# A hybrid decoder trunk on one core: six adaLN modulation tiles go through ScalarE and GpSimd in the front, and the second half's values are projected during the first route

## The chip, the core and the metric

The kernel runs on one core of a Trainium2 chip. The metric is device time in microseconds of a whole execution. The median of three runs of the kernel before is 1696.7 us (1696.28 to 1697.83).

## What is computed

Two layers over 256 tokens of width 1024, all in float32. Layer 0 mixes with a dilated attention beside a pooling mixer, layer 1 with a short gated convolution. Behind each mixer stands PEER, a mixer that retrieves 16 of 16384 experts for each token and each of 8 heads. Every norm is modulated by six vectors made from the conditioning vector c. Cut to what matters:

```python
c_act = jax.nn.silu(c)
for layer in range(DEPTH):
    mod = c_act @ ada_w[layer] + ada_b[layer]          # 1024 -> 6 * 1024
    sh1, sc1, g1, sh2, sc2, g2 = jnp.split(mod, 6, axis=-1)
    h = rms_norm(x, norm_mix_g[layer]) * (1.0 + sc1) + sh1
    if layer % 2 == 0:
        q, k, v, u = jnp.split(h @ ab_w_in[e], [512, 1024, 1536], axis=-1)
        q = rms_norm(q, ab_q_gain[e]); k = rms_norm(k, ab_k_gain[e])
        y = concat([dilated_sliding_attention(q, k, v), multiscale_pool(u, ...)]) @ ab_w_out[e]
    else:
        y = short_gated_conv(h, ...)
    x = x + g1 * y
    h = rms_norm(x, norm_ffn_g[layer]) * (1.0 + sc2) + sh2
    x = x + g2 * peer_ffn(h, ...)
# peer_ffn: q = h @ w_q; scores against two sets of 128 keys; top 16 of each, top 16 of the 256 sums;
# sum over the chosen experts e of softmax_e * gelu(u_tab[e] . h) * v_tab[e]
```

## The kernel before

**Tokens and visits.** The 256 tokens are two chunks of 128. A chunk in a layer is a visit, four in all (v = 2 * layer + chunk). A visit's PEER needs 128 * 8 * 16 expert rows, and the kernel fetches them with 128 gathers: each is one indirect DMA by GpSimd (L552) that brings 128 rows of 8 KB (u and v of one expert side by side), 1.05 MB, into one slot of `ring`, which has nine. VectorE takes the dot products with a replica of the tokens (L1268), ScalarE the gelu and the weighted selection matrix (L1022, L1028), TensorE adds the v halves into two PSUM banks (L838). A slot is free again when TensorE has summed it. `wg` (L572, GpSimd) makes the weights of 16 gathers at a time.

**Routing.** For each head: `query` (weights `w_q` through `wring`, L783), `key` (L797), three `route` steps and `pick` on VectorE (top 16s), and `relay` (L808), which hands the indices and gates to `ids` and `gs`. The first gather can only be issued when `relay(0,0)` has been read. `hrep` (L821) makes the four replicas of a chunk's tokens.

**Weights.** All other weights stream from SP's queue through three slots of `wring`, 1.05 MB each, in the order in which they are used: a slot's next load waits for its use (L494). The eight loads of `w_in` go to places of their own, four in `hrep`, four in the ring's slots 0 to 3, ahead of the gathers.

**Modulation.** `ada` has 12 tiles of 512 columns for each layer, each two loads ("halves") of 1.05 MB. Tile 2*part+half belongs to part sh1, sc1, g1, sh2, sc2, g2. Before, tiles go one of two ways. `modpart` on TensorE (L600, eight matmuls of 512 columns with the silu of c as a 32-wide operand), copied to `modsum` by ScalarE (L876). Or `dmod` on VectorE (L1086, L1088): multiply-adds of 512 columns with a column of silu, straight from the slot. Either way `mod` (L615/L617 for g1 and g2, else L621) sums over the partitions on TensorE, and VectorE (L1103) or ScalarE (L889) reads the result. VectorE has tiles 4 to 9 of layer 0; TensorE has 0 to 3 of layer 0 in the opening, and all others during the gathers.

**The order.** One list, `order`, holds every stage, and each engine runs its share of it strictly in that order. The front (everything ahead of the first gather) is written out by hand: opening (norm, tiles 0 to 3), then `in(i, c)` (L649: q, k, v, u for i = 0 to 3, chunk c), q and k norm, attention and pooling of chunk 0, output projection, residual, second norm, first queries and route. The second chunk's `in` is computed there too, among it `in(2,1)`, its values; its attention comes later. Behind the front, stages are dealt to positions among the 512 gathers by `lane`. PSUM banks are fixed by stage (`fills`): T0 and T1 serve the transposes, queries, `hrep` and layer 1's `mod`.

The transient tiles of the front (`qk`, `sq`, `utok`, `poolm`, `dT`) lie in ring slots 5 to 8. So the fourth gather is followed by a wait for the pooling of chunk 1 and its q and k transposes (L545 to L547).

## Time and profile before

| | |
|---|---|
| median of the runs | 1696.7 us |
| the profiled execution | 1693.97 us, span 1692.2 |
| busy, share of the span | TensorE 70%, VectorE 62%, GpSimd 36%, ScalarE 28% |
| moved by DMA | 667.87 MB, of it 536.90 by the gathers |
| mean rate over the span | 395 GB/s |
| granted TensorE clock, mean | 0.788 of full |

The span runs from the first to the last instruction. Engines are PE (TensorE matmul), PEld (its weight loads), DVE (VectorE), ACT (ScalarE), POOL (GpSimd), SP (the queue of the streamed weights). In the rows `out<-in` are tiles by name, `xN` the number of instructions, and in square brackets stands the idle time before an instruction with what ended it. The clock is the share of full TensorE speed that was granted.

### The profile page before, as it was taken

How to read it: one execution, taken by the hardware profiler on the slowest of the kernel's cores; microseconds unless marked ns; L12 is line 12 of the kernel's file. 1: busy time of each engine (PE TensorE's matmuls, PEld its weight loads, DVE VectorE, ACT ScalarE, POOL GpSimd, SP SyncE). 2: the span in 40 equal slices, each digit the busy share in tenths (PEclk: the TensorE clock that was granted, in tenths of full speed). 3: DMA queues.
4: the chain of work that ended last, by engine and by line, in shares of the span. 5: the costliest groups of instructions: out<-in, count | busy, mean ns of one | idle time of the engine just before them, and what ended most of it. 6: DMA issues, size and time to landing. Idle time of an engine off the chain costs nothing.

```text
span 1692.2 us, 19596 instructions
## 1 busy us (share of the span) xinstructions
PE 1176.9 (70%) x6696; PEld 483.0 (29%) x6696; DVE 1057.1 (62%) x2444; ACT 475.1 (28%) x1499; POOL 609.5 (36%) x548
## 2 busy tenths in 40 slices
PE   6986686767757677677757688776676766655565
PEld 2545331222313224333213256322222211100100
DVE  2553667665455575666676674676467777777744
ACT  1302533222223232222233321232233322332221
POOL 0000334544223434334344432344344544444441
PEclk8998787779868868877878799987787766677766
DMA  9754989999999999999999999999999999999995
GB/s 383 284 196 142 395 315 422 421 421 421 421 421 421 420 421 420 420 418 420 421 421 421 417 420 418 410 394 422 422 421 421 421 422 420 419 421 421 422 420 231
DMA packets 92856, 667.87 MB, mean 395 GB/s; under 512 B 10428, under 2 KB 10940, under 8 KB 11860
## 3 DMA queue, kind: packets, MB, share of 16 engines
q0 software_dynamic: 73728, 536.90, 76.7%
q1 hardware_dynamic: 19028, 129.71, 19.1%
q8 instruction: 53, 0.87, 0.2%
q14 instruction: 47, 0.39, 0.1%
HBM read 665.52 MB, written 1.05 MB: 394 GB/s over the span
## 4 chain that ended last, share of the span: by engine, by line
DMA 39%; PE 32%; DVE 15%; issue 6%; ACT 5%; POOL 1%; ACTq 0%; DVEq 0%; POOLq 0%; SPq 0%
DMA t_ring<-in_uv,t_ids 36%; PE p_t L783 6%; PE p_a L838 5%; DVE t_ring L1268 5%; PE p_b L838 4%; PE p_a L765 3%; PE p_b L649 2%; PE p_a L649 2%; ACT L1022 1%; PE p_b L765 1%; DMA t_wring<-in_w_conv 1%; POOL t_ring L552 1%; ACT t_wt L1028 1%; PE p_t L821 1%; PE p_a L746 1%
## 5 line engine op out<-in xcount | busy, mean ns | idle before, releaser
L552 POOL DMA_INDIRECT t_ring<-in_uv,t_ids x512 | 573.4, 1120 | 1054.1 <-PE p_a L838 473.1
L1268 DVE CUSTOM_DVE_ANT_0 t_ring<-t_ring,t_hrep 128x1024 f32<-128x1024 f32 x512 | 629.6, 1247 | 436.5 <-DMA t_ring<-in_uv,t_ids 274.5
L838 PE MATMUL p_b<-t_ring,t_wt 128*32 128x512 f32 x1024 | 347.7, 847 | 236.1 <-ACT t_wt L1028 234.2
L838 PE MATMUL p_a<-t_ring,t_wt 128*32 128x512 f32 x1024 | 318.7, 767 | 219.6 <-ACT t_wt L1028 218.6
L1022 ACT ACTIVATE t_gel<-t_dots 128x1 f32<-128x1 f32 x512 | 102.7, 201 | 637.0 <-DVE t_dots L1268 629.0
L1028 ACT ACTIVATE t_wt<-t_wg,t_gel 128x32 f32<-128x32 f32 x512 | 164.5, 321 | 104.9 <-PE p_a L838 34.7
L838 PEld LDWEIGHTS p_b<-t_ring,t_wt 128*32 128x32 f32 x1024 | 42.5, 125 | 483.4 <-ACT t_wt L1028 479.8
L838 PEld LDWEIGHTS p_a<-t_ring,t_wt 128*32 128x32 f32 x1024 | 41.8, 120 | 402.1 <-ACT t_wt L1028 386.3
L783 PE MATMUL p_t<-t_hT,t_wring 128*128 128x128 f32 (+1 forms) x768 | 126.1, 326 | 3.5 <-ACT t_hT L905 2.3
L783 PEld LDWEIGHTS p_t<-t_hT,t_wring 128*128 128x128 f32 x768 | 113.4, 203 | 31.7 <-issue 23.3
L1022 ACT ACT_TABLE_LOAD x35 | 44.9, 1283 | 55.0 <-DVE t_dots L1268 54.8
L765 PE MATMUL p_b<-t_hT,t_wring 128*128 128x128 f32 x384 | 45.7, 280 | 4.5 <-DMA t_wring<-in_w_conv 4.1
L765 PEld LDWEIGHTS p_a<-t_hT,t_wring 128*128 128x128 f32 x384 | 47.0, 206 | 5.8 <-issue 5.8
L765 PE MATMUL p_a<-t_hT,t_wring 128*128 128x128 f32 x384 | 47.7, 290 | 0.0
L1213 DVE MAX8 t_v<-t_S 128x8 f32<-128x128 f32 x64 | 18.7, 292 | 46.0 <-ACT t_S L988 45.9
L765 PEld LDWEIGHTS p_b<-t_hT,t_wring 128*128 128x128 f32 x384 | 44.2, 195 | 9.5 <-issue 7.5
L821 PE MATMUL p_t<-t_ident,t_hT 128*32 128x128 f32 x1024 | 41.8, 293 | 2.1 <-issue 2.1
L1268 DVE DVE_READ_ACCUMULATOR2_ANT t_dots<- 128x1 f32 x512 | 42.0, 82 | 0.0
L995 ACT ACT_TABLE_LOAD x30 | 38.5, 1283 | 0.5
L821 PEld LDWEIGHTS p_t<-t_ident,t_hT 128*32 128x32 f32 x1024 | 34.4, 116 | 12.6 <-issue 10.8
L600 PE MATMUL p_t<-t_wring,t_silu 128*32 128x512 f32 x160 | 33.2, 726 | 5.6 <-DMA t_wring<-in_ada 5.6
L572 POOL TENSOR_TENSOR t_wg<-t_ident,t_gs 128x512 f32<-128x512 f32 x32 | 35.9, 1122 | 0.7
(170 smaller groups left out, 1032.8 us busy)
## 6 DMA issues: line engine op xcount, KB each, us to landing
t_wring<-in_ada SPq DMA_DIRECT2D x48, 1024.0 KB, 9.5
t_wring<-in_w_q SPq DMA_DIRECT2D x24, 1024.0 KB, 10.7
t_wring<-in_w_conv SPq DMA_DIRECT2D x24, 1024.0 KB, 11.0
t_wring<-in_w_out SPq DMA_DIRECT2D x16, 1024.0 KB, 8.8
t_ring<-in_uv,t_ids POOLq DMA_INDIRECT x512, 18.1
t_hrep<-in_w_in SPq DMA_DIRECT2D x4, 1024.0 KB, 11.5
t_ring<-in_w_in SPq DMA_DIRECT2D x4, 1024.0 KB, 23.1
t_x<-in_x SPq DMA_DIRECT2D x1, 1024.0 KB, 7.5
```

The source lines that it names most:

```text
L552: nc.gpsimd.indirect_dma_start(out=ring[:, u % RING, :], out_offset=None, in_=a[f"uv{v // CHUNKS}"], in_offset=bass.IndirectOffsetOnAxis(a ...
L572: nc.gpsimd.tensor_tensor(wg[:, n % 2, :, :], ident4[:, :].unsqueeze(1).to_broadcast([P, PK, BLK]), gs[:, v % CHUNKS, PK * h:PK * h + PK]. ...
L600: last = nc.tensor.matmul(bank[32 * q:32 * q + 32, :], silu32[:, 4 * half + q, :], w[:, q, :], start=half == 0, stop=half == 1, tile_posit ...
L649: last = nc.tensor.matmul(bank[:, :], hT[:, kk, c * P:(c + 1) * P], w[:, k, :], start=kk == 0, stop=kk == KC - 1)
L765: last = nc.tensor.matmul(bank[:, at_:at_ + P], w[:, j, k, :], hT[:, k, c * P:(c + 1) * P], start=k == 0, stop=k == KC - 1)
L783: last = nc.tensor.matmul(bank[:, s * n:(s + 1) * n], w[:, s, k, :], hT[:, k, 0:T] if both else hT[:, k, c * P:(c + 1) * P], start=k == 0, ...
L821: last = nc.tensor.matmul(bank[BLK * s:BLK * s + BLK, j * P:(j + 1) * P], hT[:, 4 * half + j, t:t + BLK], ident[:, :], start=True, stop=Tr ...
L838: last = nc.tensor.matmul(bank[BLK * b:BLK * b + BLK, :], wt[:, n % 2, s, :], ring[:, u % RING, D + half * NT:D + (half + 1) * NT], start= ...
L995: nc.scalar.activation(egate[:, n % 2, :], egate[:, n % 2, :], ACT.Exp, accum_out=gsum[:, n % 2:n % 2 + 1]).then_inc(gexp, 1)
L1022: nc.scalar.activation(gel[:, n % 2, :], dots[:, n % 2, :], ACT.Gelu).then_inc(gelued, 1)
L1028: last = nc.scalar.activation(wt[:, n % 2, s, :], wg[:, (PH * v + u // PK) % 2, u % PK, :], ACT.Copy, scale=gel[:, n % 2, s:s + 1])
L1268: last = nc.vector.tensor_tensor_reduce(out=ring[:, u % RING, 0:D], in0=ring[:, u % RING, 0:D], in1=hrep[:, v % CHUNKS, u % QUAD, :], scal ...
```

## The change

1. Tiles 0 and 1 of layer 0 go to VectorE (`dmod`) in the opening; tiles 2 and 3 stay on TensorE.
2. Six tiles (`POOL_TILES`: 10 and 11 of layer 0; 2, 3, 0, 1 of layer 1) leave TensorE and the gather stage. Each is loaded by GpSimd's own queue in four pieces of 0.52 MB (`load_piece`) into two buffers in ring slot 4. ScalarE multiplies a piece in place by silu (two activations of 512 columns), GpSimd adds it to the tile's sum (one addition for a tile's first piece, otherwise two) and then issues the load of the piece after next. The 24 `pmod` steps are dealt into the front, one behind every second stage. GpSimd starts behind `mod(0,3)`.
3. The sums lie in `wg`, ring slot 5 and `grow`. `mod(1,0)` and `mod(1,1)` follow the second norm of chunk 0 directly; `mod(1,2)`, `mod(1,3)`, `mod(0,10)` and `mod(0,11)` follow `poolout(1)`, ahead of the first gather.
4. `in(2,1)` leaves the front and stands under the first route step. `qkT(1,0)` and `qkT(1,1)` come ahead of `normT(0,1)`. The replicas `hrep(0,*)` follow the relay instead of being mixed into the route.
5. The front's tiles and `w_in` lie in other ring slots, and the first nine gathers wait for other stages.
6. `mods(1, (2, 3, 4))` starts at step 32 and not 46 of the lane.

```diff
-VECTOR_PARTS = ((0, 2), (0, 3), (0, 4))
+VECTOR_TILES = [(0, i) for i in (0, 1, 4, 5, 6, 7, 8, 9)]
+POOL_TILES = [(0, 10), (0, 11), (1, 2), (1, 3), (1, 0), (1, 1)]
+PIECES = 4
...
-            lane(mods(layer, (5,)), g0 + 20, g0 + 36)
...
-            lane(mods(layer + 1, (0, 1)), g0 + 36, g0 + 46)
-            lane(mods(layer + 1, (2, 3, 4)), g0 + 46, end)
+            lane(mods(layer + 1, (2, 3, 4)), g0 + 32, end)
...
-    d = iter([s for part in (2, 3, 4) for s in mods(0, (part,)) if s[0] == "dmod"])
-    order = [("norm", 0, 0)] + mods(0, (0, 1)) + normed(0, 0)[1:]
-    order += [("in", 0, 0), ("norm", 1, 0), next(d), ("in", 1, 0), next(d)] + normed(1, 0)[1:]
-    order += [("qknorm", 0), ("mod", 0, 4), ("in", 2, 0), next(d), ("qkT", 0, 0), ("qkT", 0, 1), next(d), ("in", 3, 0)]
-    order += [("score", 0, 0), ("mod", 0, 5), ("pool", 0), ("score", 0, 1), next(d), ("in", 0, 1), ("probT", 0, 0), next(d)]
-    order += [("poolout", 0), ("value", 0, 0), ("mod", 0, 6), ("in", 1, 1), next(d), ("probT", 0, 1), ("qknorm", 1), next(d)]
-    order += [("value", 0, 1), ("outp", 0, 0), ("mod", 0, 7), ("attout", 0), next(d), ("in", 2, 1), ("attT", 0), next(d)]
-    order += [("outp", 0, 1), ("mod", 0, 8), next(d), ("in", 3, 1), next(d), ("out", 0, 0), ("out", 0, 1), ("mod", 0, 9)]
-    order += [("outread", 0, 0), ("outread", 0, 1)] + normed(0, 1)
-    order += queries(0, [0]) + between(routing(0, [0]), queries(0, [1]) + replicas(0), 1)
-    order += [("qkT", 1, i) for i in range(2)] + [("pool", 1), ("poolout", 1)]
+    d = iter([("dmod", *tile, half) for tile in VECTOR_TILES for half in range(2)])
+    order = [next(d), ("norm", 0, 0), next(d), ("mod", 0, 0), next(d), next(d), ("modpart", 0, 2), ("mod", 0, 1)]
+    order += [("modpart", 0, 3), ("mod", 0, 2), ("mod", 0, 3)] + normed(0, 0)[1:]
+    front = [("in", 0, 0), ("norm", 1, 0), next(d), ("in", 1, 0), next(d)] + normed(1, 0)[1:]
+    front += [("qknorm", 0), ("mod", 0, 4), ("in", 2, 0), next(d), ("qkT", 0, 0), ("qkT", 0, 1), next(d), ("in", 3, 0)]
+    front += [("score", 0, 0), ("mod", 0, 5), ("pool", 0), ("score", 0, 1), next(d), ("in", 0, 1), ("probT", 0, 0), next(d)]
+    front += [("poolout", 0), ("value", 0, 0), ("mod", 0, 6), ("in", 1, 1), next(d), ("probT", 0, 1), ("qknorm", 1), next(d)]
+    front += [("value", 0, 1), ("outp", 0, 0), ("mod", 0, 7), ("attout", 0), next(d), ("in", 3, 1), ("attT", 0), next(d)]
+    front += [("outp", 0, 1), ("mod", 0, 8), next(d), next(d), ("out", 0, 0), ("out", 0, 1), ("mod", 0, 9)]
+    order += between(front, [("pmod", *tile, p) for tile in POOL_TILES for p in range(PIECES)], 2)
+    order += [("outread", 0, 0), ("outread", 0, 1), ("norm", 0, 1)] + [("mod", *tile) for tile in POOL_TILES[4:]]
+    order += [("qkT", 1, 0), ("qkT", 1, 1)] + normed(0, 1)[1:]
+    order += queries(0, [0]) + between(routing(0, [0]), [("in", 2, 1)] + queries(0, [1]), 1)
+    order += replicas(0) + [("pool", 1), ("poolout", 1)] + [("mod", *tile) for tile in POOL_TILES[2:4] + POOL_TILES[:2]]
...
-        qk = ring[:, RING - 1, :].rearrange("p (c n) -> p c n", c=CHUNKS)
-        sq = ring[:, RING - 2, 0:1024]
-        utok = ring[:, RING - 2, 1024:2048].rearrange("p (c n) -> p c n", c=CHUNKS)
-        poolm = ring[:, RING - 3, 0:1536].rearrange("p (w g t) -> p w g t", w=3, g=GROUPS)
-        poolw = ring[:, RING - 3, 1536:2048].rearrange("p (g t) -> p g t", g=GROUPS)
-        dT = ring[:, RING - 4, 0:1024].rearrange("p (c g t) -> p c g t", c=CHUNKS, g=GROUPS)
+        qk = ring[:, 2, :].rearrange("p (c n) -> p c n", c=CHUNKS)
+        sq = ring[:, 3, 0:1024]
+        utok = ring[:, 3, 1024:2048].rearrange("p (c n) -> p c n", c=CHUNKS)
+        dT = ring[:, 5, 0:1024].rearrange("p (c g t) -> p c g t", c=CHUNKS, g=GROUPS)
+        poolm = ring[:, 6, 0:1536].rearrange("p (w g t) -> p w g t", w=3, g=GROUPS)
+        poolw = ring[:, 6, 1536:2048].rearrange("p (g t) -> p g t", g=GROUPS)
+        piece = ring[:, 4, :].rearrange("p (b q n) -> p b q n", b=2, q=2)
+        def sums_of(layer, i):
+            if (layer, i) not in POOL_TILES:
+                return modsum[:, i % 2, :]
+            return {(1, 0): wg[:, 0, :, :].rearrange("p k b -> p (k b)"), (1, 1): wg[:, 1, :, :].rearrange("p k b -> p (k b)"),
+                    (1, 2): ring[:, 5, 2 * NT:3 * NT], (1, 3): ring[:, 5, 3 * NT:4 * NT],
+                    (0, 10): grow[:, 1, 0:NT], (0, 11): grow[:, 1, NT:D]}[layer, i]
         def w_in_at(n):
             if n < 4:
                 return hrep[:, n // 2, n % 2 * 2:n % 2 * 2 + 2, :].rearrange("p b d -> p (b d)")
-            return ring[:, n - 4, :]
+            return ring[:, (7, 8, 0, 1)[n - 4], :]
...
-                if n < 4:
-                    wait_full(pool, "in", 2 + n // 2, 1)
+                if n < 2:
+                    wait_full(pool, "in", 3, 1)
+                elif n == 2:
+                    wait_full(pool, "qkT", 1, 1)
+                elif n == 4:
+                    pool.wait_ge(pool_added, len(POOL_TILES))
+                elif n == 5:
+                    wait_full(pool, "poolout", 1)
+                    wait_full(pool, "mod", 1, 2)
+                    wait_full(pool, "mod", 1, 3)
+                elif n < 7:
+                    wait_full(pool, "pool", 1)
                 elif n < LEAD:
-                    wait_full(pool, "poolout", 1)
-                    wait_full(pool, "pool", 1)
-                    wait_full(pool, "qkT", 1, 1)
+                    wait_full(pool, "in", 2, 1)
                 else:
                     wait_summed(pool, n - LEAD)
...
+                    wait_full(pool, "mod", 1, 0)
+                    wait_full(pool, "mod", 1, 1)
...
+            def load_piece(m):
+                layer, i = POOL_TILES[m // PIECES]
+                half, part = divmod(m % PIECES, 2)
+                rows = a["ada"][layer, i, half].rearrange("p (b n) -> p b n", b=2)
+                pool.dma_start(piece[:, m % 2, :, :].rearrange("p q n -> p (q n)"), rows[:, part, :])\
+                    .then_inc(piece_in[m % 2], 16)
+            links = [0]
+            def link(ins):
+                links[0] += 1
+                ins.then_inc(pool_chain, 1)
+                pool.wait_ge(pool_chain, links[0])
+            def pmod(layer, i, p):
+                m = PIECES * POOL_TILES.index((layer, i)) + p
+                sums = sums_of(layer, i)
+                if m == 0:
+                    wait_full(pool, "mod", 0, 3)
+                    load_piece(0)
+                    load_piece(1)
+                pool.wait_ge(scaled, m + 1)
+                if p == 0:
+                    last = nc.gpsimd.tensor_tensor(sums, piece[:, m % 2, 0, :], piece[:, m % 2, 1, :], ALU.add)
+                else:
+                    link(nc.gpsimd.tensor_tensor(sums, sums, piece[:, m % 2, 0, :], ALU.add))
+                    last = nc.gpsimd.tensor_tensor(sums, sums, piece[:, m % 2, 1, :], ALU.add)
+                if p == PIECES - 1:
+                    last.then_inc(pool_added, 1)
+                    pool.wait_ge(pool_added, m // PIECES + 1)
+                else:
+                    link(last)
+                if m + 2 < PIECES * len(POOL_TILES):
+                    load_piece(m + 2)
...
-                if (layer, i // 2) in VECTOR_PARTS:
+                if (layer, i) in POOL_TILES:
+                    pe.wait_ge(pool_added, POOL_TILES.index((layer, i)) + 1)
+                elif (layer, i) in VECTOR_TILES:
                     pe.wait_ge(mod_added, nth["dmod", layer, i, 1] + 1)
                 else:
...
-                before = [s for s in nth if s[0] == "mod" and nth[s] == nth["mod", layer, i] - 2]
-                if before:
-                    wait_full(act, *before[0])
+                before = summed_tiles.index(("mod", layer, i)) - 2
+                if before >= 0:
+                    wait_full(act, *summed_tiles[before])
...
+            def pmod(layer, i, p):
+                m = PIECES * POOL_TILES.index((layer, i)) + p
+                if m == 0:
+                    act.wait_ge(silu_step, 4)
+                act.wait_ge(piece_in[m % 2], 16 * (m // 2 + 1))
+                for q in range(2):
+                    k = 2 * p + q
+                    last = nc.scalar.activation(piece[:, m % 2, q, :], piece[:, m % 2, q, :], ACT.Copy,
+                                                scale=silu32[:, k, 31:32])
+                last.then_inc(scaled, 1)
...
-                if half == 0:
-                    before = [s for s in nth if s[0] == "mod" and nth[s] == nth["mod", layer, i] - 2]
-                    wait_full(dve, *before[0])
+                before = summed_tiles.index(("mod", layer, i)) - 2
+                if half == 0 and before >= 0:
+                    wait_full(dve, *summed_tiles[before])
+                elif half == 0:
+                    dve.wait_ge(silu_step, 4)
```

## Rows read from the trace of the kernel before

**Rows 1.** Stretches: busy microseconds of each engine, granted clock, DMA share, GB/s.

```profile
core 0: us, PE busy (x) PEld busy (x) DVE busy (x) ACT busy (x) POOL busy (x), PEclk, DMA share, GB/s
60.00:140.00 80.00, 67.95 (x221) 35.45 (x219) 43.52 (x80) 12.52 (x39) 0.00 (x0) 0.93 0.57 200
...
165.00:240.00 75.00, 51.55 (x331) 26.66 (x324) 46.12 (x118) 36.58 (x89) 26.30 (x26) 0.77 0.89 346
280.00:640.00 360.00, 248.13 (x1502) 102.80 (x1503) 214.88 (x503) 103.37 (x327) 137.48 (x120) 0.78 1.01 421
...
1400.00:1600.00 200.00, 120.86 (x532) 24.37 (x532) 144.33 (x331) 58.57 (x196) 90.25 (x83) 0.71 1.01 420
```

**Rows 2.** The chain of waits in the front: start, length, what.

```profile
105.10 8.88 PE p_b L649 x16
...
119.66 7.13 PE p_b L649 x16
...
142.33 1.13 PE p_t L633 x4
...
143.57 2.92 ACT t_hT L905 x8
...
146.57 5.32 PE p_t L783 x32
...
163.78 0.28 PE p_s L808 x30
```

**Rows 3.** GpSimd's timeline around the first gathers: start, length, instruction.

```profile
164.89 1.09 POOL L552 DMA_INDIRECT t_ring<-in_uv,t_ids  x1 [164.44 <-ACT t_gs L1006]
166.28 0.94 POOL L552 DMA_INDIRECT t_ring<-in_uv,t_ids  x1 [0.30 <-issue]
...
174.31 0.94 POOL L552 DMA_INDIRECT t_ring<-in_uv,t_ids  x1 [4.59 <-PE p_t L677]
...
180.33 1.05 POOL L572 TENSOR_TENSOR t_wg<-t_ident,t_gs 128x512 f32<-128x512 f32 x1
```

**Rows 4.** Timeline of the front: a half of a tile on VectorE, and `in(1,0)`'s copy.

```profile
43.73 3.11 DVE L1088 SCALAR_TENSOR_TENSOR t_modsum<-t_wring,t_silu,t_modsum 128x512 f32<-128x512 f32 x4 [3.89 <-DMA t_wring<-in_ada]
...
52.24 0.60 ACT L913 ACTIVATE t_ring<-p_a 128x512 f32<-128x512 f32 x1 [5.23 <-PE p_a L649]
```

**Rows 5.** Timeline of the opening: TensorE's second and last half, and `mod(0,3)`.

```profile
12.07 1.93 PE L600 MATMUL p_b<-t_wring,t_silu 128*32 128x512 f32 x8 [3.87 <-DMA t_wring<-in_ada]
...
27.57 1.06 PE L600 MATMUL p_b<-t_wring,t_silu 128*32 128x512 f32 x8 [1.55 <-DMA t_wring<-in_ada]
...
30.16 1.74 PE L621 MATMUL p_b<-t_ones,t_modsum 128*128 128x1 f32 x8 [0.54 <-DVE t_modcol L1107]
```

**Rows 6.** Gather issue, dot product, weights product: groups, then ns min/median/max.

```profile
L552 POOL DMA_INDIRECT t_ring<-in_uv,t_ids x512 | 573.4, 1120 | 1054.1 <-PE p_a L838 473.1
L1268 DVE CUSTOM_DVE_ANT_0 t_ring<-t_ring,t_hrep 128x1024 f32<-128x1024 f32 x512 | 629.6, 1247 | 436.5 <-DMA t_ring<-in_uv,t_ids 274.5
...
L552 POOL DMA_INDIRECT t_ring<-in_uv,t_ids x512: 934/941/1995, 164.9 to 1663.6; - x171
...
L572 POOL TENSOR_TENSOR t_wg<-t_ident,t_gs x32: 1053/1056/1427, 180.3 to 1641.6; 128x512 f32<-128x512 f32 x32
```

**Rows 7.** Issue to landing: all gathers; SP's loads from 118 us; last `w_in`.

```profile
DMA to landing us min/median/max: 5.3/18.1/31.5
...
DMA to landing us min/median/max: 4.8/5.0/5.1
...
DMA to landing us min/median/max: 24.5/25.5/26.5
```

**Rows 8.** ScalarE from SBUF with a column as scale, ns min/median/max.

```profile
L894 ACT ACTIVATE t_hm<-t_x,t_small x8: 1140/1147/1151, 12.5 to 1102.9; 128x1024 f32<-128x1024 f32 x8
...
L1028 ACT ACTIVATE t_wt<-t_wg,t_gel x512: 321/321/323, 181.7 to 1683.3; 128x32 f32<-128x32 f32 x171
```

**Rows 9.** Timeline: a dot product on VectorE and a weights product on GpSimd.

```profile
419.28 1.23 DVE L1268 CUSTOM_DVE_ANT_0 t_ring<-t_ring,t_hrep 128x1024 f32<-128x1024 f32 x1 [0.93 <-DMA t_ring<-in_uv,t_ids]
...
419.98 1.43 POOL L572 TENSOR_TENSOR t_wg<-t_ident,t_gs 128x512 f32<-128x512 f32 x1
```

20 lines of the change are left out of this document (13 added, 7 removed).

## The prediction, made before the changed kernel ran

> **What bounds the kernel now.** I read the table of stretches first. From 280 to 640 us, and again from 1400 to 1600, the 16 DMA engines are busy all the time at 421 and 420 GB/s, while no engine passes 72% [rows 1]. In that stage time is bytes: what leaves it is worth its size over the rate. The front is the opposite: between 60 and 140 us the DMA engines move 200 GB/s [rows 1]. So two things set the end: the instant at which the gathers begin, and the bytes that are moved after it. Second I read the chain of waits in the front. It is TensorE with short visits to the other engines; at 142.3 the transposes of the second norm start, at 146.6 the first query [rows 2]. Third, GpSimd's timeline: it does nothing until 164.9, when the first index list is there; it issues four gathers, waits for the pooling to leave the ring, issues five more from 174.3, and builds the first weights at 180.3 [rows 3]. GpSimd and ScalarE have much idle time in the front, and that is where the change puts work.
>
> **What the change takes out.** Twelve halves of `ada` (tiles 10 and 11 of layer 0, 0 to 3 of layer 1), each one SP load of 1.05 MB, leave the gather stage: 12.6 MB. At the 421 GB/s that the stretch holding most of them shows [rows 1] this is **29.9 us**. TensorE's part of these tiles (L600, 0.6 us per matmul) goes too, for nothing, since the engine is no bound there. A stretch with few weight loads shows whether gathers alone fill the rate: 1400 to 1600 is at 420 GB/s with VectorE at 72% [rows 1]. So the whole 29.9 should come back, if the gathers begin on time.
>
> **The opening.** Layer 0's tiles 0 and 1 move from TensorE to VectorE. A half costs VectorE 3.1 us [rows 4] where it cost TensorE 1.93 or less [rows 5]. Half 0 lands at 6.1 and is used at 9.1; the norm follows as before (9.2 to 12.5), so half 1 (landed at 12.07) ends at 15.7, not 14.0. Then VectorE waits for TensorE's `mod(0,0)` (1.8 us at the lower of the two clocks, which the engine shows after it has waited; the row of 1.74 [rows 5]), and takes halves 2 and 3 from 18.0 to 24.0. With three weight slots, load 4 is issued at 15.7, load 5 at 20.9, loads 6 and 7 at 24.0 and 24.4. An SP load with the DMA engines to itself lands in 4.8 to 5.1 [rows 7], the pair by 31.5. Before, the eighth half landed at 27.57 and `mod(0,3)` ended at 31.9 [rows 5]; now I get 35.8: **3.9 us later**. The `w_in` loads behind it in SP's queue are issued up to 4.5 us later; the last two, issued at 29, landed 25 us later [rows 7], at 54 to 56, for a use at 62.8 on TensorE. With the added bytes they land near 64 for a use at 67: no price, but the cover is thin, and beyond it the price is one for one.
>
> **The chain of pieces.** Six tiles in four pieces of 0.52 MB, 24 in all, pass GpSimd's load, ScalarE's two multiplications, GpSimd's two additions (one in a tile's first piece), and only then the load of the piece after next. ScalarE takes the pieces in its program order, piece 1 behind the copy of `in(1,0)`. That copy was at 52.2 [rows 4] and is now at 56.2; so piece 1 is scaled at 58.2 and added at **61**. From there 11 links of two pieces each remain. One link without disturbance:
> - two additions: the weights' 128x512 product takes 1.06 [rows 6], so 2.12, and an estimated 0.12 for each handshake: 2.36;
> - 0.30 gap in front of a DMA issue [rows 3];
> - landing: the quickest gather of 1.05 MB takes 5.3 from its issue [rows 7]. Half the bytes take 1.25 less. I take 4.2;
> - ScalarE: 128x1024 from SBUF with a column as scale takes 1.147 and 128x32 takes 0.321 [rows 8], so 0.83 ns a column, 0.72 for 512 columns and some 0.63 for the second, overlapped: 1.35; two semaphores 0.2.
>
> Sum 8.4. No row shows GpSimd's direct load; its landing lies between the 3.6 of an SP load (4.9 less 1.25) and the whole gather's 5.3; I keep near the gather's, as the engine that issues is the same. GpSimd's own work for a piece, 3.8, is under half a link, so the link counts. Disturbance while VectorE sums its own tiles and SP loads (until about 140): SP moves 200 of 421 GB/s, I take 0.7 more for landing. VectorE's operations that read two SBUF tiles fill some 33 us of these 84 (nine halves of 3.1, the q and k norm, the residual). A weights product that found VectorE's dot product running took 1.43 in place of 1.05, and ended 0.98 behind it [rows 9]; gather issues take 1.12 in the mean against 0.94 undisturbed, while the dot product (629.6 us) is on for 37% of the span [rows 6]. So 0.2 for each addition and 0.2 for the issue. ScalarE's front work between pieces 0.3. Sum 10.0. Then 7.9 links lie in the 79 us to 140, and 3.1 at 8.4 behind: **the last piece is added at 166**. Bounds: 153 if every link is quiet; 178 if each addition and issue waits out a whole VectorE operation (0.75 three times: 11.6 until 150).
>
> The Trainium skill ("SBUF — State Buffer", section "Who interferes with whom") says that VectorE with two SBUF inputs and a GpSimd instruction that reads SBUF take one port in turns, whichever began first blocking the other for its whole length. By that rule the trace agrees (the 1.43), and it speaks against this change: the bound of 178 is what strict turns in VectorE's bursts would give. The skill's "DMA: Bandwidth & Descriptors" ("Anatomy of one DMA — SWDGE (gpsimd) path") has about 2.0 us fixed and bytes over 436 GB/s for such a load, an estimate of 3.2 here; the sum by it would be a last piece near 155, by my rows 166.
>
> **Who waits for it.** TensorE's `mod(1,1)` stands ahead of `qkT(1,*)` and `normT(0,1)` and needs all 24 pieces. Without the chain TensorE would be there at 142.3 + 3.9 - 8.9 (the `in(2,1)` that leaves the front) = 137 [rows 2]. So from 137 to 166 the route, the queries, everything stands behind this wait. Behind it: the `mod` after a wait 1.9, its reader 0.3, `qkT` 0.9 and its eight copies 2.3, `normT`'s eight 2.9 [rows 2]: query 0 begins 8.3 behind the last piece, at 174.3. It was at 146.6: **27.7 us late**.
>
> **The route and the first gathers.** From query to first gather took 18.3 [rows 2, 3]. `in(2,1)` now lies under the route on VectorE, ahead of query 1, and `key(0,1)` in front of the relay. On TensorE: query and key 6.5, `in(2,1)` 7.5 (its 16 matmuls took 8.88, those of `in(3,1)` 7.13 [rows 2]), query 1 with its key 4.9: 18.9 behind the query's start, where the relay stood at 17.2 [rows 2]: 2 us late. The four replicas (7.7 us) now all follow the relay; then pool, poolout, `mod(1,2)`, `mod(1,3)`, some 7.5 with their readers. Five gathers go at once, the sixth 35.3 behind the query, and the weights end at 41.3 where they ended 34.8 behind it [rows 3]. **6.5 us late**, as nothing is weighed before. The early gathers do not repay it, since VectorE and TensorE set the pace there (165 to 240: 346 GB/s [rows 1]).
>
> **Sum:** 27.7 + 6.5 - 29.9 = +4.3 us. The profiled execution took 1693.97 (span 1692.2, 1.8 around it), so 1698.3; the median of the runs is 2.7 above it: **1701**. In short, the change in time is the end of the last piece less 161.7. I call 0.2% (3.4 us) the least that this kernel's measurement can tell.
>
> **Rivals.**
> 1. *The forecast*: the chain ends at 160 to 171, from -2 to +9 us. For it: ScalarE's order ties piece 1 to 56, and 11 links of 9.5 follow.
> 2. *The chain is quick (the other side)*: the direct load lands in under 4.2 and VectorE's bursts cost little. At a mean link of 8.4 it ends at 153.4: 8.3 us faster, 1688. It decides from a mean link under 8.85. For it: the DMA engines are more than half idle from 60 to 140; against it: issue and additions are both seen stretched.
> 3. *Turns with VectorE*: end at 178, 16.3 slower, 1713. For it: the 1.43 above [rows 9], and VectorE's own sums run back to back, 3.11 for four [rows 4]; against it: the mean stretch of an issue is only 0.18.
> 4. *The chain is hidden*: it ends by 137, and the front is as long as before: 25 us faster, 1672. That needs links of 6.8, below the quiet sum.
> 5. *The bytes do not come back*: another resource binds the gather stage once the weights are gone; up to 30 us more. The 420 GB/s of the stretch from 1400 us is against it.
>
> **How the numbers follow.** Forecast 0.44 (half of it over +3.4), quick chain 0.29, turns 0.18, hidden 0.04, bytes 0.05. Faster 0.29 + 0.04 = 0.33; same 0.22; slower 0.22 + 0.18 + 0.05 = 0.45. The range goes from 1687 (quick, with a microsecond to spare) to 1714 (turns), which leaves out rivals 4 and 5 and the tails of the others.
>
> **What the new profile would show.** Right: TensorE idle from about 137 until near 166, released by GpSimd's additions (L615 or L621's successor); ScalarE in the front ended by DMA of the piece; piece loads every 5 us; weights near 215; the gather stage at 420 GB/s and some 30 us shorter. Wrong: TensorE's wait ends before 158 or after 171; the opening is later by other than 4; additions above 1.3 in the mean (rival 3); a last link much under 8.4; a rate under 415 GB/s behind 300 us (rival 5).

## The result and the profile after

The changed kernel takes 1711.2 us (median of 4 runs, 1710.3 to 1711.7) where the kernel before, beside it on the same chip, takes 1696.5 (1695.1 to 1697.8): ratio 1.0086, 95% interval 1.0070 to 1.0102. It is 14.7 us slower. The forecast was 1701, with 0.45 on "slower" (by over 0.2%), and a range of 1687 to 1714.

The stretches of the profile after (columns as in [rows 1]):

```profile
core 0: us, PE busy (x) PEld busy (x) DVE busy (x) ACT busy (x) POOL busy (x), PEclk, DMA share, GB/s
60.00:140.00 80.00, 62.53 (x182) 33.09 (x183) 52.69 (x73) 32.82 (x74) 47.18 (x44) 0.83 0.72 261
165.00:240.00 75.00, 50.56 (x468) 34.37 (x468) 22.50 (x79) 25.10 (x58) 20.60 (x20) 0.75 0.49 179
280.00:640.00 360.00, 252.92 (x1464) 99.86 (x1464) 234.27 (x538) 106.21 (x341) 149.09 (x129) 0.78 1.00 415
1400.00:1600.00 200.00, 120.08 (x526) 24.64 (x528) 145.64 (x337) 58.08 (x194) 91.65 (x83) 0.71 1.01 421
```

The pieces fill the front from 200 to 261 GB/s, and the stretch from 165 to 240 us has fallen from 346 to 179 [rows 1]. From 300 us on the rate is 420 to 421 GB/s again (the 415 holds 20 us at 327). So the 29.9 us of bytes did come back; the front took more than that.

TensorE's timeline (start, length, line, instruction, idle time and what ended it): the last own tile of the front, then the wait for the last piece.

```profile
158.53 0.95 PE L694 MATMUL p_b<-t_ones,t_modsum 128*128 128x1 f32 x8
...
174.81 1.86 PE L694 MATMUL p_b<-t_ones,t_wg 128*128 128x1 f32 x8 [13.53 <-POOL t_wg L637]
```

The chain of waits behind it, to hold against [rows 2]:

```profile
174.81 1.86 PE p_b L694 x8
...
180.16 2.90 ACT t_hT L991 x8
...
183.16 6.17 PE p_t L856 x32
...
190.52 6.87 PE p_b L722 x16
```

GpSimd's timeline, to hold against [rows 3]:

```profile
173.50 1.26 POOL L637 TENSOR_TENSOR t_wg<-t_wg,t_ring 128x512 f32<-128x512 f32 x1
204.97 0.99 POOL L581 DMA_INDIRECT t_ring<-in_uv,t_ids  x1 [30.21 <-issue]
...
216.95 0.94 POOL L581 DMA_INDIRECT t_ring<-in_uv,t_ids  x1 [8.49 <-PE p_t L742]
...
227.62 1.05 POOL L603 TENSOR_TENSOR t_wg<-t_ident,t_gs 128x512 f32<-128x512 f32 x1
234.39 0.97 POOL L581 DMA_INDIRECT t_ring<-in_uv,t_ids  x1 [5.72 <-PE p_a L911]
```

TensorE waits until 174.8 for the last addition and starts query 0 at 183.2, 36.6 later than before. Three gathers go, the fourth waits 8.5 for TensorE's `pool(1)`, the weights are built at 227.6 and the tenth gather goes at 234.4, where it went at 184.2 before. That is 50.2 late; less 29.9 of bytes it is +20.3. The profiled spans differ by 17.7 (1709.9 and 1692.2), the medians by 14.7.

Three more views: GpSimd's piece loads (ns min/median/max, then landing), what ScalarE waited for from 40 to 200 us (total, times, longest), and one of those waits in ScalarE's timeline.

```profile
L612 POOL DMA_DIRECT2D t_ring<-in_ada x24: 566/567/714, 37.9 to 166.8; - x24
...
DMA to landing us min/median/max: 3.8/6.2/13.0
```

```profile
ACT t_ring L974 <- DMA t_ring<-in_ada: 63.2, 18, 5.8
```

```profile
76.24 1.33 ACT L974 ACTIVATE t_ring<-t_ring,t_silu 128x512 f32<-128x512 f32 x2 [4.66 <-DMA t_ring<-in_ada]
77.48 1.12 ACT L1005 ACTIVATE t_keep<-p_t,t_cols 128x128 f32<-128x128 f32 x4
```

The landing is 6.2 at the median, not the 4.2 to 4.9 of the sum, and ScalarE stood 63.2 us in front of pieces that had not landed. The front's work that follows a piece in its program, like the copy at 77.48, stands behind that wait.

### The profile page after: what moved, and what is told of

It reads as the page before. It is cut to its first block, busy times and chain, and to the rows that moved or that the text cites. A ratio compares the mean times of both kernels' runs of the same rounds, so it can differ in the third digit from the quotient of the medians.

```text
span 1709.9 us, 19441 instructions
## 1 busy us (share of the span) xinstructions
PE 1170.1 (68%) x6568; PEld 485.6 (28%) x6568; DVE 1092.5 (64%) x2460; ACT 502.0 (29%) x1539; POOL 682.3 (40%) x614
## 4 chain that ended last, share of the span: by engine, by line
DMA 35%; PE 27%; DVE 15%; issue 6%; ACT 5%; POOL 1%; ACTq 0%; DVEq 0%; POOLq 0%
DMA t_ring<-in_uv,t_ids 33%; PE p_t L856 6%; DVE t_ring L1356 6%; PE p_a L911 5%; PE p_b L911 4%; PE p_a L838 3%; PE p_b L838 2%; DMA t_wring<-in_w_conv 1%; ACT L1108 1%; PE p_t L894 1%; ACT t_wt L1114 1%; PE p_b L819 1%; DVE t_cand L1303 1%; ACT t_gel L1108 1%; POOL t_ring L581 1%
## 5 line engine op out<-in xcount | busy, mean ns | idle before, releaser
L1356 DVE CUSTOM_DVE_ANT_0 t_ring<-t_ring,t_hrep 128x1024 f32<-128x1024 f32 x512 | 636.1, 1260 | 396.2 <-DMA t_ring<-in_uv,t_ids 242.4
L911 PE MATMUL p_b<-t_ring,t_wt 128*32 128x512 f32 x1024 | 344.1, 842 | 238.6 <-ACT t_wt L1114 237.2
L1176 DVE SCALAR_TENSOR_TENSOR t_modsum<-t_wring,t_silu,t_modsum 128x512 f32<-128x512 f32 x56 | 56.0, 1000 | 7.2 <-DMA t_wring<-in_ada 5.3
L974 ACT ACTIVATE t_ring<-t_ring,t_silu 128x512 f32<-128x512 f32 x48 | 31.9, 713 | 63.2 <-DMA t_ring<-in_ada 63.2
## 6 DMA issues: line engine op xcount, KB each, us to landing
t_wring<-in_w_q SPq DMA_DIRECT2D x24, 1024.0 KB, 11.9
```

Source lines behind the costliest of these rows:

```text
L911: last = nc.tensor.matmul(bank[BLK * b:BLK * b + BLK, :], wt[:, n % 2, s, :], ring[:, u % RING, D + half * NT:D + (half + 1) * NT], start= ...
L974: last = nc.scalar.activation(piece[:, m % 2, q, :], piece[:, m % 2, q, :], ACT.Copy, scale=silu32[:, k, 31:32])
L1176: last = nc.vector.scalar_tensor_tensor(out=modsum[:, i % 2, :], in0=w[:, q, :], scalar=scale, in1=modsum[:, i % 2, :], op0=ALU.mult, op1= ...
L1356: last = nc.vector.tensor_tensor_reduce(out=ring[:, u % RING, 0:D], in0=ring[:, u % RING, 0:D], in1=hrep[:, v % CHUNKS, u % QUAD, :], scal ...
```

## The experiments

Twelve kernels. For each, the trace gives six instants: VectorE begins the sums of tile (0,6); TensorE's `mod(0,9)`, the end of the front's own work; the last addition of the last piece; query 0; the first and the tenth gather. "Ratio" is against the kernel before on the same chip. The diffs are against the changed kernel and show the main lines of each edit.

| kernel | (0,6) | (0,9) | last piece | query 0 | gather 1 | gather 10 | median us | ratio (95%) |
|---|---|---|---|---|---|---|---|---|
| before | 76.7 | 133.5 | | 146.6 | 164.9 | 184.2 | 1696.5 | |
| changed | 95.1 | 158.5 | 174.8 | 183.2 | 205.0 | 234.4 | 1711.2 | 1.0086 (1.0070, 1.0102) |
| order_only | 83.2 | 138.6 | | 152.7 | 173.7 | 198.7 | 1705.6 | 1.0052 (1.0035, 1.0069) |
| mods_moved | 93.5 | 160.2 | 174.5 | 182.9 | 203.7 | 225.1 | 1704.7 | 1.0051 (1.0038, 1.0064) |
| thin_pieces | 92.3 | 159.7 | 168.3 | 177.7 | 198.7 | 229.6 | 1705.5 | 1.0053 (1.0035, 1.0072) |
| no_vector_sums | 95.2 | 156.4 | 175.9 | 184.3 | 206.3 | 236.3 | 1715.9 | 1.0114 (1.0080, 1.0148) |
| tensor_opening | 91.3 | 156.2 | 173.0 | 181.4 | 202.3 | 231.1 | 1710.2 | 1.0073 (1.0050, 1.0096) |
| values_in_front | 95.5 | 171.1 | 178.6 | 188.5 | 208.3 | 238.8 | 1716.1 | 1.0114 (1.0097, 1.0131) |
| dealt | 81.8 | 150.2 | 204.2 | 165.1 | 204.5 | 237.6 | 1716.2 | 1.0115 (1.0096, 1.0135) |
| all_repaired | 81.1 | 158.3 | 207.3 | 171.7 | 207.6 | 224.4 | 1705.7 | 1.0056 (1.0039, 1.0073) |
| gpsimd_scales | 82.0 | 150.4 | 209.0 | 217.4 | 238.5 | 271.2 | 1752.3 | 1.0329 (1.0303, 1.0355) |
| two_tiles | 92.3 | 151.2 | 90.7 | 168.5 | 185.8 | 205.7 | 1706.8 | 1.0063 (1.0046, 1.0080) |
| four_tiles | 96.0 | 155.1 | 130.6 | 172.2 | 189.4 | 212.8 | 1700.7 | 1.0022 (1.0008, 1.0036) |
| four_dealt | 80.4 | 144.2 | 178.0 | 161.3 | 182.7 | 198.4 | 1687.2 | 0.9953 (0.9939, 0.9966) |

The last columns hang together. Take the tenth gather's delay less 5.0 us for each tile taken out of the gather stage (29.9 for six). Against the medians, with the kernel before that ran beside each, this is 0.4 to 6.1 us too high; against the profiled executions alone it is off by -1.1 to +2.5 us. So the question is what makes the tenth gather late.

**order_only.** The new order of the front without any piece.

```diff
-POOL_TILES = [(0, 10), (0, 11), (1, 2), (1, 3), (1, 0), (1, 1)]
+POOL_TILES = []
+            lane(mods(layer, (5,)), g0 + 20, g0 + 36)
+            lane(mods(layer + 1, (0, 1)), g0 + 36, g0 + 46)
```

> The changed kernel with the six tiles put back on TensorE among the gathers: no pieces, no chain, and all else as changed (opening on VectorE, the second half's values under the route, replicas behind the relay). Theory A (the loss lies in the chain of pieces and in the reductions ahead of the first weights): only the opening and the later first weights remain, 2 to 6 us slower than before, 1699 to 1703. Theory C (the new order itself costs most of the loss): 10 us or more slower than before, 1707 or more.

The order and the opening alone cost 9.5 us (the kernel before took 1696.1 beside it; 14.4 at the tenth gather), which lies between the two theories. The opening ended at 37.52, 5.7 later than before; tile (0,6) is 6.4 late, query 0 is 6.1 late. From query 0 to the tenth gather it takes 46.0 where before took 37.7: `in(2,1)` under the route, the replicas and the pooling behind the relay.

**mods_moved.** The changed kernel, with the late tiles out of the way of the first weights.

```diff
+    lane([("mod", *tile) for tile in POOL_TILES[:2]], 20, 24)
```

The tiles (1,2), (1,3) go with (1,0), (1,1) ahead of query 0, the tiles (0,10), (0,11) to lane steps 20 to 24.

> The changed kernel with only the four reductions behind poolout(1) moved: mod(1,2) and mod(1,3) ahead of mod(1,0), where TensorE waits for the pieces anyway, mod(0,10) and mod(0,11) to gathers 40 to 48. Theory A: the last piece stays at 175, the first weights come 8 to 11 us earlier after the first query, and the time falls by 7 to 11 us, to 1700 to 1704. Rival: the first gathers' own landing sets the pace there, and the time falls by under 3 us.

GpSimd's timeline:

```profile
203.73 0.99 POOL L582 DMA_INDIRECT t_ring<-in_uv,t_ids  x1 [29.28 <-issue]
...
213.81 0.94 POOL L582 DMA_INDIRECT t_ring<-in_uv,t_ids  x1 [6.59 <-PE p_t L743]
...
221.22 1.05 POOL L604 TENSOR_TENSOR t_wg<-t_ident,t_gs 128x512 f32<-128x512 f32 x1
225.12 0.97 POOL L582 DMA_INDIRECT t_ring<-in_uv,t_ids  x1 [2.85 <-PE p_a L912]
```

The first gather goes 1.2 earlier, the tenth 9.3 earlier: 6.5 us by the medians, a little under theory A. The four tiles between the pooling and the first weights, two of them in the wide form (1.3 to 2.1 us a matmul pair, with ScalarE's copies and its `gelu` table load behind), held the first weighing. The sum of the prediction had priced the two narrow ones and not the two wide ones.

**thin_pieces.** Of each piece the first quarter alone is loaded (256 columns of 1024); the rest of the buffer holds zeros or old products.

```diff
-pool.dma_start(piece[:, m % 2, :, :].rearrange("p q n -> p (q n)"), rows[:, part, :])
+pool.dma_start(piece[:, m % 2, 0, 0:256], rows[:, part, 0:256])
```

> The changed kernel with a quarter of the bytes of each piece loaded (256 of 1024 columns a row, the rest zeros; so the six tiles are not computed in full); as many loads, multiplications, additions and waits as before. Theory A (landing, stretched by SP's loads, makes the long link): the median landing falls from 6.2 to about 3.5, a link of two pieces from 10.3 to about 8, the last piece from 175 to 150 to 155, the time by 18 to 24 us, to 1687 to 1693. Theory B (VectorE and GpSimd waiting for each other makes it): a link stays at 9.5 or more, the last piece is not before 166, and the time falls by under 9 us.

Landing and ScalarE's waits from 40 to 200 us:

```profile
DMA to landing us min/median/max: 2.6/3.6/7.0
```

```profile
ACT t_ring L977 <- DMA t_ring<-in_ada: 39.4, 12, 6.5
ACT t_ring L1002 <- PE p_b L725: 17.4, 3, 11.5
```

The landing fell from 6.2 to 3.6, which over 11 links would be 28 us. The chain ended 6.4 earlier, and a link still took 9.55: theory B's numbers, though its reason falls with no_vector_sums below. The rest went into the other wait on ScalarE: it now stands 11.5 us at a copy of TensorE's projection while a landed piece waits behind it. And the front's own end came no earlier (159.7, changed 158.5). The bytes explain a part of the chain and nothing of the front's end.

**no_vector_sums.** VectorE leaves out three of four terms in each half of its tiles from (0,4) on.

```diff
-                for q in range(4):
+                terms = 4 if i < 4 else 1
+                for q in range(terms):
```

> The changed kernel where VectorE takes only the first quarter of each half of tiles 4 to 9 of layer 0 (so these tiles are not computed in full): 36 of its two-input operations of 0.75 us leave the front, all loads stay. Theory A: GpSimd's additions fall to 1.26 us each, the last piece comes 3 to 6 us earlier (169 to 172), the time falls by 3 to 6 us. Theory B: the last piece comes at 160 or before, the time falls by 14 us or more.

Landing, and the second additions into two of the sums (ns min/median/max):

```profile
DMA to landing us min/median/max: 3.8/6.5/12.7
```

```profile
L637 POOL TENSOR_TENSOR t_grow<-t_grow,t_ring x6: 1262/1268/1330, 58.2 to 91.8; 128x512 f32<-128x512 f32 x6
L637 POOL TENSOR_TENSOR t_ring<-t_ring x6: 1262/1276/1332, 100.0 to 128.1; 128x512 f32<-128x512 f32 x6
```

The additions are all quick now (medians of 1.27 and 1.28; in the changed kernel 1.29 and 1.59), yet the chain ends at 175.9, and at 1715.9 us the kernel is slower, not faster: both theories missed. Why it is slower is not shown. The turns with VectorE exist, but they do not set the chain's end. That disposes of rival 3 as the cause.

**tensor_opening.** Tiles 0 and 1 of the opening back on TensorE.

```diff
-VECTOR_TILES = [(0, i) for i in (0, 1, 4, 5, 6, 7, 8, 9)]
+VECTOR_TILES = [(0, i) for i in (4, 5, 6, 7, 8, 9)]
```

> The changed kernel, but modulation tiles 0 and 1 of the opening are summed by TensorE again, as before the change; the rest stays. In the changed kernel the fourth tile of the opening ended at 37.6 us, before the change at 31.9. Theory A (the whole front and the chain of pieces hang on the end of the opening, so it passes through one for one): the first row gather about 199 instead of 205.0, and 1704.5 to 1707 us where the changed kernel takes 1711.2. Rival B (what follows is set by landings that share the chip's memory with the ring's loads; an earlier start meets more of them, and the chain ends where it did): 1709 to 1712.

1710.2 where the changed kernel took 1711.2: nothing that can be told from zero. The front begins earlier, tile (0,6) gains 3.8, but the last piece only 1.8. The first gather gained 2.7. The time lies in rival B's range; what in the chain took back the start's gain is not shown.

**values_in_front.** `in(2,1)` back in the front, behind `in(3,1)`.

```diff
-("in", 3, 1), ("attT", 0), next(d)]
+("in", 3, 1), ("attT", 0), next(d), ("in", 2, 1)]
```

> The changed kernel, but the second half's values are projected again in the front, behind in(3,1), where TensorE afterwards waits for the last piece; no more is altered. In the changed kernel query 0 to the first gather took 21.8 us (183.2 to 205.0), before 18.3: TensorE did in(2,1) (6.9 us) and query 1 there, and ScalarE, in its program's order, had to copy both ahead of the exponentials of the first pick. Theory A (that order is what the first route waits for): first gather about 201.5, 1707 to 1708.5 us. Rival B (VectorE's route alone sets it): first gather at 205, 1710.5 to 1712.

Both theories missed: it is 4.9 us slower than the changed kernel. ScalarE's timeline shows why.

```profile
141.99 0.58 ACT L1045 ACTIVATE t_keep<-p_t 128x512 f32<-128x512 f32 x1
147.40 1.33 ACT L974 ACTIVATE t_ring<-t_ring,t_silu 128x512 f32<-128x512 f32 x2 [4.83 <-DMA t_ring<-in_ada]
148.64 0.57 ACT L999 ACTIVATE t_keep<-p_b 128x512 f32<-128x512 f32 x1
```

The copy of `in(2,1)` (148.64, ready at 144.4) stands behind a piece that landed at 147.4; behind the copy stands the next use of its bank, an output projection, and the front ends at 171.1. Seven microseconds of TensorE in a place where it seemed to wait moved the front by 12.5.

**dealt.** Pieces one to every three stages up to the relay; the tiles (1,0), (1,1) behind it.

```diff
-    order += between(front, [("pmod", *tile, p) for tile in POOL_TILES for p in range(PIECES)], 2)
+    front += [("outread", 0, 0), ("outread", 0, 1), ("norm", 0, 1), ("qkT", 1, 0), ("qkT", 1, 1)] + normed(0, 1)[1:]
+    front += queries(0, [0]) + between(routing(0, [0]), [("in", 2, 1)] + queries(0, [1]), 1)
+    order += between(front, [("pmod", *tile, p) for tile in POOL_TILES for p in range(PIECES)], 3)
+    order += [("mod", *tile) for tile in POOL_TILES[4:]]
```

> The changed kernel, but its 24 pieces are dealt one to every three stages from the first projection up to the first relay, not one to every two up to the end of the front, and the tiles (1,0) and (1,1) are summed by TensorE behind the relay, not ahead of query 0. So neither TensorE nor ScalarE stands in front of query 0 for the last piece. Theory A (what costs is that query 0 stands behind the last piece; the chain itself may end at 175 at no loss): query 0 at 153 to 158, relay at 175 to 180, first gather 176 to 182 instead of 205.0, time 1684 to 1691 us. Rival B (in lockstep with stages further apart the chain gets longer by as much as query 0 gains): last piece at 195 or later, first gather at 200, 1703 to 1711 us.

GpSimd's timeline at three places:

```profile
132.18 1.27 POOL L634 TENSOR_TENSOR t_ring<-t_ring 128x512 f32<-128x512 f32 x1 [14.45 <-ACT t_ring L974]
...
162.34 1.26 POOL L634 TENSOR_TENSOR t_wg<-t_ring 128x512 f32<-128x512 f32 x1 [13.53 <-ACT t_ring L974]
...
173.01 1.25 POOL L636 TENSOR_TENSOR t_wg<-t_wg,t_ring 128x512 f32<-128x512 f32 x1 [8.55 <-ACT t_ring L974]
...
202.94 1.26 POOL L637 TENSOR_TENSOR t_wg<-t_wg,t_ring 128x512 f32<-128x512 f32 x1
204.48 0.99 POOL L581 DMA_INDIRECT t_ring<-in_uv,t_ids  x1 [0.28 <-POOL t_wg L637]
```

Query 0 gained 18 us and went to 165.1; the chain lost 29 and ended at 204.2. In the gaps of 14.5, 13.5 and 8.6 us GpSimd waits for ScalarE, which stands at a stage of the front. The first gather is where it was. This is rival B's mechanism, with a time 5 us above its range.

What the table shows beside it: tile (0,6) begins at 81.8, no later than without any piece (order_only 83.2), although five pieces have been multiplied by then and the sixth is under way. ScalarE's timeline:

```profile
61.67 1.33 ACT L974 ACTIVATE t_ring<-t_ring,t_silu 128x512 f32<-128x512 f32 x2 [0.91 <-DMA t_ring<-in_ada]
...
69.47 1.33 ACT L974 ACTIVATE t_ring<-t_ring,t_silu 128x512 f32<-128x512 f32 x2 [0.78 <-DMA t_ring<-in_ada]
```

With three stages between two pieces, a piece has all but landed when its turn comes, and ScalarE waits at most 0.9 us where it waited up to 4.7 in the changed kernel. So up to this tile the products cost the front nothing; the waits do.

**all_repaired.** As dealt, with the opening on TensorE, `in(2,1)` behind `in(3,1)`, pooling ahead of the norm, replicas in the route, and the late tiles in the lane.

```diff
+    front += [("outread", 0, 0), ("outread", 0, 1), ("qkT", 1, 0), ("qkT", 1, 1), ("pool", 1), ("poolout", 1)] + normed(0, 1)
+    front += queries(0, [0]) + between(routing(0, [0]), queries(0, [1]) + replicas(0), 1)
```

> The pieces dealt up to the first relay as in dealt, and beside it: the opening on TensorE as before the change, in(2,1) in the front, the transposes and pooling of the second half ahead of the first normed transposes (so that the fourth gather finds its slot free), the replicas between the steps of the first route as before the change, and the tiles (0,10), (0,11) summed in lane steps 20 to 24 of the gathers. Theory A (the costs found so far add up: 5.7 opening, 3.5 values, about 9 for the fourth gather's wait, 6 for the late tiles, and some 25 for query 0 behind the chain, as far as the end of the chain, then near 169, lets them): first gather 170 to 174, tenth gather 190 to 196 instead of 234.4, time 1667 to 1676 us. Rival B (the loads of pieces and ring take from each other, and what the gathers gain the ring's own loads lose): 1680 to 1690 us. Rival C (the chain in lockstep ends near 190): 1690 to 1697.

Theory A missed by 30 us, and rivals B and C missed too. From the first to the tenth gather it now takes 16.8 (changed 29.4), so these repairs work; but the chain ended at 207.3. Against dealt the repairs are worth 10.5 us; the end of the chain took the rest.

**gpsimd_scales.** GpSimd multiplies too; ScalarE has nothing to do with the pieces.

```diff
-                pool.wait_ge(scaled, m + 1)
+                pool.wait_ge(piece_in[m % 2], 16 * (m // 2 + 1))
+                for q in range(2):
+                    product = nc.gpsimd.tensor_scalar(piece[:, m % 2, q, :], piece[:, m % 2, q, :],
+                                                      silu32[:, 2 * p + q, 31:32], None, ALU.mult)
+                link(product)
```

> The changed kernel, but GpSimd multiplies each piece itself, in place, ahead of its additions; ScalarE has nothing to do with the pieces. All waits of the front's own stages on ScalarE for pieces are gone; GpSimd has about 2 us more for each piece. What is asked is why the front's own stages (tile (0,9), the last of them) ended at 158.5 in the changed kernel and at 138.6 in order_only. Theory A (the front's ScalarE stages stand behind pieces that have not landed): tile (0,9) at 138 to 145, whatever the chain does; the chain, at about 5.6 us a piece, ends at 180 to 190. Rival B (memory traffic, or GpSimd and VectorE sharing reads, delays the front's weights and sums): tile (0,9) at 155 or later. Time 1712 to 1722 us in either case, since query 0 stands behind the last piece.

VectorE's sums of tile (0,6), and GpSimd's multiplication:

```profile
81.99 1.14 DVE L1167 TENSOR_SCALAR t_modsum<-t_wring,t_silu 128x512 f32<-128x512 f32 x1
83.16 9.51 DVE L1169 SCALAR_TENSOR_TENSOR t_modsum<-t_wring,t_silu,t_modsum 128x512 f32<-128x512 f32 x7
```

```profile
L636 POOL TENSOR_SCALAR t_ring<-t_ring,t_silu x48: 1557/1572/2125, 46.1 to 204.8; 128x512 f32<-128x512 f32 x48
```

The front is free up to tile (0,6): it begins at 82.0, as with no pieces at all (83.2), and not at 95.1. So in this first part ScalarE's share in the pieces costs 12 to 13 us, and by dealt it is the waits and not the products. From there to `mod(0,9)` it takes 68.4, against 55.4 in order_only: VectorE's eight terms take 10.7 us for tile (0,6) and 8.4 for tile (0,9), in place of 6.0, while GpSimd works almost without a pause. So (0,9) at 150.4 lies between my two theories, and both hold in part. The chain (209.0) and the time came out far later than either had them. The product costs 1.57 us on GpSimd (0.71 on ScalarE) and the kernel 41 us: GpSimd alone is no way out.

**two_tiles.** Tiles (0,10) and (0,11) only; TensorE opens; `in(2,1)` behind the norm.

```diff
+POOL_TILES = [(0, 10), (0, 11)]
+    order += [("outread", 0, 0), ("outread", 0, 1), ("norm", 0, 1), ("in", 2, 1)] + normed(0, 1)[1:] + queries(0, [0])
```

> Only the tiles (0,10) and (0,11) go over ScalarE and GpSimd (8 pieces, one to every two stages), and they are summed by TensorE in lane steps 20 to 24; tiles (1,0) to (1,3) are loaded and summed in the lanes as before the change. The opening is on TensorE; in(2,1) stands behind the norm, where TensorE waits for it; the second half's transposes and pooling and the replicas stand between the steps of the first route. Bytes off the full stretch: 4.2 MB, 10.0 us at 421 GB/s. Theory A (what costs is the length of the chain and its turns on ScalarE, so a third of it, over by 100 us, costs the front at most 5 us): 1688 to 1692 us. Rival B (any piece costs the front its full turn, about 20 us / 24 = 0.8 us each, and the new order costs 5 more): 1697 to 1699. Rival C (the bytes are back, the front not later at all): 1686.5.

ScalarE's timeline in the dense part of the front, and VectorE's wait for the first score:

```profile
72.74 1.33 ACT L970 ACTIVATE t_ring<-t_ring,t_silu 128x512 f32<-128x512 f32 x2 [4.06 <-DMA t_ring<-in_ada]
73.98 1.12 ACT L1001 ACTIVATE t_keep<-p_t,t_cols 128x128 f32<-128x128 f32 x4
78.20 1.33 ACT L970 ACTIVATE t_ring<-t_ring,t_silu 128x512 f32<-128x512 f32 x2 [3.10 <-DMA t_ring<-in_ada]
```

```profile
61.91 1.37 DVE L1170 TENSOR_SCALAR t_modsum<-t_wring,t_silu 128x512 f32<-128x512 f32 x1
63.32 8.15 DVE L1172 SCALAR_TENSOR_TENSOR t_modsum<-t_wring,t_silu,t_modsum 128x512 f32<-128x512 f32 x7
82.88 0.69 DVE L1235 TENSOR_TENSOR t_keep<-p_s,t_keep 128x512 f32<-128x512 f32 x1 [11.42 <-PE p_s L758]
```

Tile (0,6) begins at 92.3 (tensor_opening, with 24 pieces, 91.3): up to there the two kernels deal the same pieces to the same places. Over the rest of the front, up to (0,9), the 16 pieces more cost 6.0 us. Each time ScalarE waits 3 to 4 us for a piece while the transposed keys and queries behind it are ready, and the score reaches VectorE 11.4 us after it went idle (5.6 in order_only). All three expectations for the time missed (1706.8). Of the 17.7 us that tile (0,9) is late against the kernel before, 15.6 arise ahead of tile (0,6). It is not how many pieces there are, but where they stand.

A part of this delay is TensorE's clock. Its timeline and its row from 80 to 90 us (columns as in [rows 1]):

```profile
80.70 2.04 PE L758 MATMUL p_s<-t_keep 64*128 64x128 f32 x8 [9.40 <-ACT t_keep L1001]
```

```profile
80.00:90.00 10.00, 9.30 (x26) 5.87 (x27) 1.55 (x3) 6.43 (x18) 7.13 (x7) 0.50 0.18 56
```

After the wait of 9.4 us the granted clock is 0.50, the lower of its two levels, and the eight matmuls of the score take 2.04 us. In four_dealt below, where TensorE does not wait there, the same stretch has 1.00 and the score takes 1.16. The score starts 7.9 us later here than in four_dealt, tile (0,6) 11.9 later: about 4 us come from the slow matmuls between. The clock is at 0.50 from 80 to 90 us in the changed kernel too, and at 1.00 in the kernel before, order_only, dealt and gpsimd_scales.

**four_tiles.** The same with (1,2) and (1,3), 16 pieces.

```diff
+POOL_TILES = [(0, 10), (0, 11), (1, 2), (1, 3)]
+            lane(mods(layer + 1, (0,)), g0 + 40, g0 + 46)
```

> As two_tiles, but with the tiles (1,2) and (1,3) too (16 pieces, over within the front; their sums lie in the weight buffers and are summed by TensorE behind the first relay). Bytes off the full stretch: 8.4 MB, 19.9 us. Theory A (the chain is over before query 0; the front is later by the turns on ScalarE, about 0.8 us for each of the 16 pieces, 13 us, less what its idle time hides): 1686 to 1692 us. Rival B (the turns cost more than the bytes return): 1697 to 1703. Rival C (no cost in the front): 1677.

1700.7: 20 us of bytes returned, 28.6 late at the tenth gather. That is in rival B's range. Its front is only 3.9 later at (0,9) than with eight pieces, which supports the reading above.

**four_dealt.** The same four tiles, with three things altered against four_tiles: the order of the kernel before (with the second half's transposes and pooling ahead of the norm), the first piece only from the 15th stage on, and then one to every three stages.

```diff
-    order += between(front, [("pmod", *tile, p) for tile in POOL_TILES for p in range(PIECES)], 2)
+    order += front[:14] + between(front[14:], [("pmod", *tile, p) for tile in POOL_TILES for p in range(PIECES)], 3)
```

> The four tiles of four_tiles, but the order of the front's own stages is that of the kernel before (in(2,1) behind attout, in(3,1) behind the ninth tile), the second half's transposes and pooling stand where TensorE waits for the norm, the pieces are dealt from the 15th stage of the front on, one to every three stages up to the first relay, and the tiles (1,2), (1,3) are summed right behind the relay, ahead of two of the replicas. In two_tiles, gpsimd_scales and order_only the sums of tile (0,6) on VectorE began at 92.3, 82.0 and 83.2 us: pieces among the stages between 45 and 90 us, where the front is dense, stop ScalarE with the front behind it. Theory A (it is where the pieces stand in ScalarE's order that costs the front): tile (0,6) begins at 77 to 81 (before 76.7), tile (0,9) summed by TensorE at 138 to 143 (four_tiles 155.1, before 133.5), first gather at 170 to 176, 1682 to 1688 us. Rival B (the pieces cost their turn wherever they stand): tile (0,9) at 150 or later, 1694 to 1700. Rival C (the front is in time, but the last pieces are now late and hold the gathers): first gather at 185 or later, 1690 to 1697.

TensorE's score and its row from 80 to 90 us, ScalarE's first piece, VectorE around the first scores, then GpSimd's first gathers:

```profile
72.84 1.16 PE L759 MATMUL p_s<-t_keep 64*128 64x128 f32 x8
```

```profile
80.00:90.00 10.00, 9.03 (x42) 5.76 (x41) 8.54 (x11) 6.21 (x18) 7.06 (x7) 1.00 0.62 193
```

```profile
77.82 1.32 ACT L971 ACTIVATE t_ring<-t_ring,t_silu 128x512 f32<-128x512 f32 x2
```

```profile
74.13 0.69 DVE L1236 TENSOR_TENSOR t_keep<-p_s,t_keep 128x512 f32<-128x512 f32 x1 [5.56 <-PE p_s L759]
...
80.43 0.48 DVE L1171 TENSOR_SCALAR t_modsum<-t_wring,t_silu 128x512 f32<-128x512 f32 x1
```

```profile
176.68 1.27 POOL L634 TENSOR_TENSOR t_wg<-t_wg,t_ring 128x512 f32<-128x512 f32 x1
182.67 0.99 POOL L578 DMA_INDIRECT t_ring<-in_uv,t_ids  x1 [4.72 <-issue]
...
198.40 0.96 POOL L578 DMA_INDIRECT t_ring<-in_uv,t_ids  x1 [2.85 <-PE p_a L908]
```

1687.2 us, ratio 0.9953 (0.9939 to 0.9966): 7.2 us faster than the kernel before and the fastest of all. The first piece had long landed when its turn came, the score's wait is back at 5.56, tile (0,6) begins at 80.4, 15.5 us earlier than in four_tiles. Up to that tile the two kernels have the same stages in the same order, so this is the work of the pieces' places, but for 1.1 us by which the opening ended earlier (35.1, four_tiles 36.2). It is of the size of the 14.4 us by which the tenth gather comes earlier. Behind that tile order and places change together, and their shares are not separated. Tile (0,9) came a little later than theory A has it (144.2, not 138 to 143), and the first gather, at 182.7, lies 6.7 behind its 176: from query 0 it takes 21.4 us (before 18.3), with the last pieces in that stretch; what makes these 3 us is not shown. Theory A had the place, and the time at the upper end of its range. That pieces must keep out of the stages between 45 and 90 us, as it says, is more than the runs show: in dealt and all_repaired they stand there, three stages apart, and tile (0,6) is on time (81.8 and 81.1).

## Why the prediction was right, and which terms were not

- **In short.** Direction and range were right, the mechanism only in part, and the range held by luck. Its upper end was drawn for rival 3, the turns with VectorE, which no_vector_sums rules out; the time came near it from two other terms, a longer link and later first weights. The forecast itself (the chain ends at 160 to 171, -2 to +9 us) missed, and three of its own signs of being wrong came: the wait ended at 174.8 and not by 171, the opening was 5.7 late and not 4, the additions took 1.38 in the mean and not under 1.3. The step that failed outright is "TensorE would be there at 137".
- **Bytes.** Right: 29.9 us came back, at 420 to 421 GB/s from 300 us on. Rival 5 is out.
- **Opening.** 3.9 late forecast, 5.7 measured (`mod(0,3)` ended at 37.56). Small, and tensor_opening shows that it reaches the end only in part.
- **The chain.** Piece 1 was added at 61.7 (forecast 61). The 11 links after it took 113.0, so 10.3 each and not 9.55, and the last piece came at 174.8, not 166. The quiet parts were about right: two products 1.33 (1.35), gap 0.30; an addition is 1.26 quiet and 1.38 in the mean, not 1.06 plus 0.2; a landing 3.8 quiet but 6.2 at the median, with 7 to 8 for most of those beside an SP load. The 3.2 that the prediction estimates from the Trainium skill ("DMA: Bandwidth & Descriptors", section "Anatomy of one DMA — SWDGE (gpsimd) path") lies below the quickest landing of the trace, 3.8. (By its own row [rows 9] a weights product ended 0.90 behind the dot product, not 0.98.) By thin_pieces, though, a link is not a sum of such parts: it is also a turn on ScalarE among the front's stages.
- **Who waits.** Query 0 started 8.4 behind the last piece (forecast 8.3). But "TensorE would be there at 137" failed: `mod(0,9)` ran at 158.5, and the wait for the last piece began at 161.3. The step took a front without pieces. Of the 20 us to order_only's 138.6, ScalarE's waits for pieces before tile (0,6), with the slow clock behind them, are 12 (gpsimd_scales against the changed kernel, 13.1). The other 8 arise between (0,6) and (0,9), which takes 63.5 us in place of 55.4. With most of VectorE's sums left out (no_vector_sums) it still takes 61.2, so the stretched sums are only some 2 of the 8; later turns on ScalarE and TensorE's wait for a load of `w_out` (6.8 against 4.4) lie there too, not separated. So the forecast's rule "the end of the last piece less 161.7" had little room below. I take it that a chain that ended by 153 would still have found the front near 159, and that rivals 2 and 4, with 0.33 of the chance, were not open in this order. No run shows this outright; thin_pieces comes nearest, with the front at 159.7, and stays slower than before.
- **The route and the first weights.** Forecast 6.5 late at the end of the first weights; measured there 10.7 (45.5 behind query 0, against 34.8), and 13.6 at the tenth gather (51.2 against 37.7). Query 0 to the first gather was 21.8 (forecast 20.3). "Five gathers go at once" was misread: the fourth already waits for `pool(1)`, behind all the replicas (216.95). The other missed term is the pair of wide tiles in front of ScalarE's first `gelu`; mods_moved returns 9.3 of it at the tenth gather.
- **Turns with VectorE.** Both sides pay: GpSimd's additions 1.26 to 1.6 (at most 2.1), VectorE's eight terms 5.97 to 9.5 (two_tiles, 1.37 and 8.15). The Trainium skill ("SBUF — State Buffer", section "Who interferes with whom") describes one port taken in turns by VectorE with two SBUF inputs and by GpSimd. By it, the trace agrees in kind; no_vector_sums shows that with most of VectorE's sums gone the chain is no shorter, and gpsimd_scales that more work on GpSimd costs the front.
- **The sum.** Its +4.3 was +17.7 by the profiled spans, out of +8.8 for the chain's end and +7.1 for the first weights, less what was made up later.

The cause: ScalarE takes the front's copies and the pieces in one program order, so each late piece stops the front and each late stage of the front stops the chain. Of the 50.2 us at the tenth gather, 14.4 come with the new order and opening alone (order_only) and 35.7 with the pieces, against 29.9 of bytes returned. The Trainium skill ("PSUM — Partial Sum Buffer", section "Engine vs sequencer instructions") calls the queues of ScalarE, VectorE and GpSimd strict FIFO. The trace agrees: the 11.5 us in thin_pieces and the gaps in dealt.

## What to carry to other kernels

Work put on an engine that is 70% idle is not free if it must wait for a transfer there: it stops all that stands behind it in that engine's program. Put such a step where its data has landed by its turn: one piece to every two stages came too early here, one to every three did not stop the first part of the front. With the start behind the dense part, the old order and opening, and four tiles instead of six, +14.7 us turned into -7.2. A wait also has a price behind it, since TensorE came out of it at half its clock. Estimate a cover (here "TensorE would be there at 137") with the added work in it, not from the trace without it.

## What the runs showed of the hardware

- GpSimd's direct load: issue 0.57 us, at least 0.30 between an engine instruction and it; 0.52 MB landed in 3.8 quiet, 6.2 at the median, 13 with many SP loads under way; a quarter of the bytes 2.6, 3.6 and 7.0.
- GpSimd, 128x512 f32 from SBUF: addition of two tiles 1.26 us, product with a column 1.57; ScalarE's product 0.71.
- VectorE's product of 128x512 with a column, one SBUF tile read, took 0.49 alone and 1.37 beside GpSimd's additions (two_tiles at 61.91), so it is stretched as well as the operation that reads two.
- TensorE's granted clock from 80 to 90 us was 0.50 where the engine had waited 8.0 (changed) or 9.4 us (two_tiles) for its score, and 1.00 where it had not waited (before, order_only, dealt, gpsimd_scales, four_dealt). Eight matmuls of the score took 2.04 us at the lower level and 1.16 at the upper.
